# ScalarE squares each head ahead of the root of the one in front of it, and the sixth head's output follows the fifth's

### Which function is being tuned?

```python
gla_o = merge_heads(rms_norm(gla_o, gla_norm_w[layer]))      # units 0 to 3, one 256-wide head each
hgrn_o = merge_heads(rms_norm(hgrn_o, hgrn_norm_w[layer]))   # units 4 and 5, two 128-wide heads each
xo = merge_heads(rms_norm(xo, xattn_norm_w[layer]))          # units 6 and 7
mixed = jnp.concatenate([gla_o, hgrn_o, xo], axis=-1).astype(dtype)
mixed = mixed * jax.nn.silu(gate)
x = x + jnp.einsum('bse,ed->bsd', mixed, w_out[layer]).astype(dtype)
```

### Which lines change?

In the list of steps unit 5's `o` moves from behind unit 3's `o_norm` and unit 2's `o_split` to right behind unit 4's `o`. On ScalarE the root of unit `i - 1` is no longer taken at the head of step `o` of unit `i`, but at its own step `o_norm`, which comes after that step; so the square of unit `i` now precedes it.

```diff
@@ first_schedule
         steps += [("o_norm", q - 1)] if 1 <= q < 9 else []
         steps += [("o_split", q - 2)] if q >= 2 else []
         steps += [("wout", q - 6)] if q >= 6 else []
+    steps.remove(("o", 5))
+    steps.insert(steps.index(("o", 4)) + 1, ("o", 5))
     return steps
@@ ScalarE
                 if kind == "o":
-                    if i:
-                        norm_root(i - 1)
                     aux_freed(act, AUX[step])
                     if i >= 4:
                         aux_wait(act, AUX[("o_norm", i - 4)])
                     A(sqo[:, i % 4], ot[:, i % 4], ACT.Square).then_inc(o_squared, 1)
-                if kind == "o_norm" and i == 7:
+                if kind == "o_norm":
                     norm_root(i)
```

### What does the profiler show before the change?

The page is one execution under the profiler, slowest core; times in us unless marked ns, Lnnn a source line. Parts: engine busy times, 40 slices in busy tenths (PEclk is TensorE's granted clock), DMA queues, the critical chain, the costliest instruction groups (busy, mean ns, idle before and its releaser), DMA issues.

```text
span 1015.5 us, 21622 instructions
## 1 busy us (share of the span) xinstructions
PE 998.6 (98%) x8212; PEld 979.2 (96%) x8212; DVE 536.7 (53%) x900; ACT 486.3 (48%) x749; POOL 761.2 (75%) x598
## 2 busy tenths in 40 slices
PE   9999999999999999999999999999999999999996
PEld 7999999999999999999899999999999989999996
DVE  5925984457544444602764574466656664444103
ACT  6534324456664444444566734433255564444541
POOL 2896766656999888998386945676539649999993
PEclk9999999999999999999999999999999999999998
DMA  9564434343566555565363124434225736655661
GB/s 319 170 193 141 125 105 141 114 142 104 170 198 186 182 167 171 162 181 188 125 180 112 43 83 126 146 125 125 85 66 188 238 111 189 202 189 180 180 183 57
DMA packets 48330, 154.62 MB, mean 152 GB/s; under 512 B 6060, under 2 KB 11188, under 8 KB 48264
## 3 DMA queue, kind: packets, MB, share of 16 engines
q1 hardware_dynamic: 46112, 151.31, 48.2%
q10 hardware_dynamic: 2152, 2.38, 0.7%
HBM read 151.57 MB, written 2.10 MB: 151 GB/s over the span
## 4 chain that ended last, share of the span: by engine, by line
PE 93%; DVE 3%; ACT 1%; DMA 1%; SPq 0%; issue 0%; POOL 0%; DVEq 0%; ACTq 0%; POOLq 0%
PE panel L1669 73%; PE panel L1719 3%; PE aux L1822 3%; PE panel L1769 1%; DMA memk<-in_mem_panels 1%; PE aux L2072 1%; PE aux L2083 1%; DVE tmp L1089 1%; PE panel L1755 1%; PE aux L2046 1%; PE aux L2112 1%; PE aux L2121 1%; PE aux L2020 1%; PE aux L2035 1%; PE aux L1727 1%; DVE h L1093 1%
## 5 line engine op out<-in xcount | busy, mean ns | idle before, releaser
L626 POOL TENSOR_TENSOR wlo<-raw,whi 128x512 fp32r<-128x512 f32 x550 | 731.9, 1360 | 231.5 <-ACT whi L730 211.2
L1669 PE MATMUL panel<-xh,whi 128*128 128x256 f32 (+1 forms) x1440 | 416.5, 289 | 3.3 <-DVE xl L1078 2.5
L1669 PE MATMUL panel<-xh,wlo 128*128 128x256 f32 (+1 forms) x1440 | 410.2, 285 | 0.0
L1669 PE MATMUL panel<-xl,whi 128*128 128x256 f32 (+1 forms) x1440 | 409.4, 284 | 0.0
L730 ACT ACTIVATE whi<-raw 128x1024 fp32r<-128x1024 f32 x280 | 293.7, 1053 | 205.7 <-PE panel L1669 174.3
L1669 PEld LDWEIGHTS panel<-xh,whi 128*128 128x128 f32 x1440 | 272.6, 189 | 5.9 <-issue 2.3
L1669 PEld LDWEIGHTS panel<-xh,wlo 128*128 128x128 f32 x1440 | 272.5, 189 | 0.0
L1669 PEld LDWEIGHTS panel<-xl,whi 128*128 128x128 f32 x1440 | 271.8, 189 | 0.2
L1669 PE MATMUL panel<-hh,wlo 128*128 128x272 f32 (+1 forms) x352 | 100.4, 285 | 0.0
L1669 PE MATMUL panel<-hh,whi 128*128 128x272 f32 (+1 forms) x352 | 100.1, 284 | 0.0
L1669 PE MATMUL panel<-hl,whi 128*128 128x272 f32 (+1 forms) x352 | 99.9, 284 | 0.0
(11 more groups left out here) (329 smaller groups left out, 1577.3 us busy)
## 6 DMA issues: line engine op xcount, KB each, us to landing
raw<-in_panels SPq DMA_DIRECT2D x232, 512.0 KB, 3.5
raw<-in_down SPq DMA_DIRECT2D x32, 448.0 KB, 3.3
raw<-in_down SPq DMA_DIRECT2D x16, 512.0 KB, 3.6
memk<-in_mem_panels SPq DMA_DIRECT2D x4, 512.0 KB, 7.7
memx<-in_mem SPq DMA_DIRECT2D x4, 256.0 KB, 5.6
h<-in_x SPq DMA_DIRECT2D x1, 1024.0 KB, 8.6
spill<-h ACTq DMA_DIRECT2D x1, 1024.0 KB, 4.6
h<-spill ACTq DMA_DIRECT2D x1, 1024.0 KB, 7.1
```

Of the source, the lines that this page charges most:

```text
L626: ins = nc.gpsimd.tensor_tensor(wlo[:, slot, half], raw[:, slot, half], whi[:, slot, half].bitcast(f32), ALU.subtract)
L1669: ins = M(bank[:, 0:w], wt[:, slot, P * t:P * t + P], x[:, kk, c0:c0 + w], start=first and m == 0 and n == 0, stop=last and m == len(pairs ...
```

### What were the times without the change?

| | before |
|---|---|
| time, median of 3 (lowest to highest) | 1017.85 us (1015.29 to 1019.03) |
| the profiled execution's own time | 1017.31 us |
| its span | 1015.5 us |
| PE busy | 998.6 us, 98% |
| DVE busy | 536.7 us, 53% |
| ACT busy | 486.3 us, 48% |
| POOL busy | 761.2 us, 75% |
| granted clock, mean | 0.993 |

### Did it help?

About level: a run takes 0.21% more time than it did.

| | before | after |
|---|---|---|
| median (lowest to highest), 19 executions each | 1017.5 us (1015.29 to 1019.5) | 1019.58 us (1017.2 to 1021.07) |
| ratio, 95% interval | | 1.0021 (1.0013 to 1.0028) |
| the profiled execution's own time | 1017.31 us | 1017.20 us |
| its span | 1015.5 us | 1015.4 us |
| PE busy | 998.6 us | 997.1 us |

The kernel is 2.1 us slower. The two profiled executions don't show that in their spans: the one of after is the fastest of its 19. So the traces are compared by stage, and the part that hides the loss is looked at last. Unit 6 here is head 6 of the prediction, and so on.

A forecast was written before the change was run, and what follows sets the result against it. TensorE was taken to bound the kernel, busy for 998.6 of 1015.5 us. The terms -1.2 (waits removed) +1.5 +1.7 (panel waits) gave +2.0 us: 1019.5 us, range 1016.3 to 1022.5.

The forecast's parts named there:

- What the change removes: TensorE's two idle times of 0.37 and 0.49 us ahead of sums of squares, 1.2 us with short restarts, would go.
- What it adds on ScalarE: Roots waiting for VectorE's copy and the square: 4.9 us a head, not some 3.3, so later roots.
- The cycle of a head: On ScalarE, some 3.3 us a head today; with the square first, 4.9 us together.
- The later roots: On ScalarE, root 3 about 1.8 us later, root 5 3.5, root 6 3.0 and root 7 2.4 us.
- The waits' size: In the output projection TensorE would wait 1.5 us in the first panel and about 1.7 us in the fifth.
- The slack ahead of the first wait: The first panel's last tiles, needing head 3, have about as little slack as the fifth panel's 0.4 us.
- The place of the second wait: At the fifth panel's last two tiles, reached at about 246.0 us; VectorE's last two low parts end at 245.6.
- GpSimd's part: GpSimd is later too, but the wait in the output projection's fifth panel absorbs that; no size given.

### Why was the prediction right, with two places misread?

It said 1019.5 us, slower by 2.0 us; measured were 1019.58 us and a ratio of 1.0021.

**The cause.** The kernel is slower because TensorE, the engine that bounds it, now waits twice for low parts of the normalized heads: 1.22 us in the output projection's first panel and 1.45 us in its fifth. The fifth panel's are late since ScalarE's roots of units 5 and 6 have to wait behind the squares of units 6 and 7, which wait for VectorE's copies. With only the roots of units 5 and 6 put back ahead of the squares of units 6 and 7, and all else of the change kept, the fifth panel's wait was gone and the kernel took 1017.47 us against 1017.11 us before (ratio 1.0004, 0.9992 to 1.0016). The first panel's wait, for unit 3's low part, comes by another way: unit 3's root starts 1.7 us later counted from unit 4's output, of which 1.3 us is its sum, now behind unit 5's moved output on TensorE, and 0.4 us the square of unit 5. That is read from the trace, and the move alone isn't to blame: with only ScalarE's order changed, unit 3's low part came 1.8 us later, as unit 4's root then stood behind the copy and the square of unit 5. The wait stayed at 1.22 us with roots 5 and 6 put back, and went when unit 3's split was put ahead of unit 4's normalization too, though TensorE then waited 0.70 us for a square and 0.36 us in the fifth panel (1018.11 us).

**What the change removes: right.** Two waits for squares, put at 1.2 us with TensorE's restarts. The time from unit 4's output to the start of the projection fell from 8.15 to 6.80 us: 1.35 us.

**What it adds on ScalarE: right in kind, a little large.** The cycle of a head was put at 4.9 us in place of 3.3; it is 4.75 us, with VectorE idle for 1.94 us of it. The prediction's own terms (split, copy and square 0.6 us each, root 1.35, scale and gate 1.6) add up to 4.75 us too; its total was a slip. The later roots were put at 1.8 us for root 3, 3.5 us for root 5, 3.0 and 2.4 us for roots 6 and 7. Counted from unit 4's output they came 1.7, 3.0, 2.3 and 1.7 us later. For root 3 the size was right and the reason mostly not: it was said to stand behind squares 4 and 5, and three quarters of its delay is the later sum.

**The waits' size: right, the first partly by luck.** 1.5 and 1.7 us were forecast. Between the starts of the products on either side of each pause lie 1.50 and 1.72 us, where 0.12 us is usual; so they cost 1.4 and 1.6 us, of which 1.22 and 1.45 us are shown as idle. With the 1.35 us won, and a slower first product after each stop, the time from unit 4's output to the end of the steps after the projection became 1.9 us longer.

**The slack ahead of the first wait: wrong.** The step was that unit 3's tile had about 0.4 us of slack in the first panel, as little as the fifth panel's last ones. In the kernel before, its low part ended at 229.79 us and its first product started at 231.27 us: 1.5 us of slack. The low part's timeline row there:

```profile
229.11 0.68 DVE L1300 TENSOR_TENSOR mixl<-ot,mixh 128x512 fp32r<-128x512 f32 x1
```

Counted from unit 4's output the low part came 1.5 us later and TensorE was due there 1.3 us sooner, which less the slack leaves a wait of 1.3 us. The prediction's own figures, root 3 late by 1.8 us, TensorE sooner by 1.2 us and 0.4 us of slack, would give 2.6 us and not the 1.5 us that it wrote, for which it shows no working. So that the first wait came out at its size is in part luck.

**The place of the second wait: wrong.** The step was that TensorE would stop at the fifth panel's last two tiles, which need unit 7, VectorE's last low part. It stopped 12 products into the panel, at the fifth tile, which needs unit 6. In the list of steps unit 6's split stands behind unit 7's scaling and gating on VectorE, so both units' low parts come as a pair at the end. The first of that pair took 1.76 us, the second 0.68 us; when the second was due, TensorE had already paid. The first of a pair behind one wait is needed sooner than the last, and in the kernel before it was no farther from the edge: it was ready at 245.0 us (243.23 + 1.78) and used at 245.32 us, 0.3 us of slack, where the last had 0.4 us.

**GpSimd's part: left small, and small it was.** It was said that its lateness would be absorbed by the fifth panel's wait; no product between 218 and 262 us waited for GpSimd's low parts in the changed kernel. Through VectorE it may have had a share in the second wait: root 7 came 1.7 us later and unit 6's low part 2.0 us, as the scaling of unit 7 took 2.01 us in place of 1.58 us while GpSimd was busy.

**Why the profiled executions hide it.** At 572 us the changed kernel runs 1.5 us behind the kernel before (the same product of line 2035 starts at 573.11 and 571.66 us); at 594 us it is level (594.40 and 594.49 us). Between 581 and 589 us the granted clock of TensorE falls to its lower level (1.2 of 2.4 GHz) in both. Stretches of 1 us, before and then after; the columns are PE busy with its instructions, granted clock, DMA share, GB/s:

```profile
581.00:582.00 1.00, 1.00 (x10) 0.84 0.00 0
582.00:583.00 1.00, 1.00 (x6) 0.50 0.08 16
...
588.00:589.00 1.00, 1.00 (x5) 0.74 0.89 360
```

```profile
584.00:585.00 1.00, 1.00 (x11) 1.00 0.00 0
585.00:586.00 1.00, 1.00 (x6) 0.53 0.00 0
...
588.00:589.00 1.00, 1.00 (x5) 0.76 0.44 37
```

Summed over the stretches, what is missing to full clock is 3.42 us before (0.16, six times 0.50, 0.26) and 1.71 us after (0.47, twice 0.50, 0.24): 1.7 us given back by the clock in this one execution, just what the change costs. It doesn't go with the change: of the four variants tried, two had a dip as long as the one of before and two as short as the one of after. And the loss stands between executions of equal clock: at a mean granted clock of 0.992 the kernel before took 1018.97 us (mean of 5), the changed one 1020.96 us (3), the one with only ScalarE's order changed 1021.32 us (2) and the one with roots 5 and 6 put back 1018.93 us (3); at 0.998 the kernel before took 1015.32 us (3) and the changed one, timed apart from the others, 1017.68 us (3). The Trainium skill, TensorE: Matmul & The Clock Gate, Part 1, names the same two levels and says that a kernel differs from run to run in how many products it does at the lower one when it starts; these traces agree on the levels and show such a difference in mid-kernel.

### What carries over to other kernels?

Moving an instruction ahead of another on an in-order engine makes the second wait for all that the first waits for. Here a square that waits for VectorE's copy was put ahead of a root that was ready, and 0.9 us of TensorE's waiting became 2.7 us. Before such a swap, ask for each item when both inputs are there; with the squares of units 1 to 5 alone taken ahead, and the output moved, the kernel was level with before (1017.47 against 1017.11 us), and not ahead of it. And where a loss is a few tenths of a per cent, compare stretches between two landmarks and medians of many executions, not two spans.

### What did the runs show of the hardware?

Some of VectorE's instructions took more than twice as long while GpSimd was busy. In the changed kernel the pair of scalings that takes 0.88 us at 233.33 us takes 2.01 us at 241.16 us, and the gating 1.66 us instead of 0.69 us, while GpSimd makes low parts of weights from 239.60 to 246.00 us without a pause. VectorE's split begun at 234.86 us, as GpSimd began its own at 234.84 us, took its usual 0.69 us, and it was GpSimd's pair that took 3.09 us in place of the 2.50 us of its pair at 221.75 us. So it isn't always VectorE that pays. All this is read from what overlaps in the trace; no run took GpSimd's work away.

GpSimd's timeline after the change:

```profile
234.84 3.09 POOL L628 TENSOR_TENSOR wlo<-raw,whi 128x512 fp32r<-128x512 f32 x2 [10.59 <-ACT whi L732]
239.60 6.40 POOL L628 TENSOR_TENSOR wlo<-raw,whi 128x512 fp32r<-128x512 f32 x4 [1.67 <-ACT whi L732]
```

The Trainium skill, GPSIMD Engine Reference, Key points, says that GpSimd shares its paths to SBUF with VectorE and that instructions of VectorE with two inputs in SBUF contend for them; scaling, gating and splitting are such instructions, and the trace agrees.

The second thing was the dip of the clock told above: it came some 340 us after the change's place and moved the span of one execution by 1.7 us, as much as the change did. Ahead of it TensorE was loaded less densely: from 570 to 580 us of the kernel before its weight loads were busy 7.62 of 10 us, against 9.99 of the 10 us before that (7.59 and 9.99 us in the changed kernel).
